# Attention: copying a unit's output out of PSUM in the round of its last value products

## The chip, the cores and the metric

The kernel runs on one core of a Trainium2 chip. The metric is the device time of one execution in microseconds (us), taken as the median of the runs of a kernel. The core has five engines with an instruction queue each: TensorE (PE in the profile; PEld is its loading of weights), VectorE (DVE), ScalarE (ACT), GpSimd (POOL) and SyncE (SP). They work through their queues in order and meet at semaphores.

## What is computed

The reference is one layer of a decoder over 1024 rows of width 1024: a gated mixer beside a sparse attention, an output projection, and a mixture of 32 experts of which each row takes four. The change touches the attention alone, whose core is this:

```python
def query_block(qb):
    s_c = einsum('bgrqd,bgcd->bgrqc', qblk, kc) * ATTN_SCALE - slopes * dist_c
    p_c = masked_softmax(s_c, dist_c >= 0)
    o_c = einsum('bgrqc,bgcd->bgrqd', p_c, vc)      # compressed keys
    ...
    o_s = einsum('bgrqm,bgqmd->bgrqd', p_s, vs)     # selected blocks
    ...
    o_w = einsum('bgrqk,bgkd->bgrqd', p_w, vw)      # sliding window
    return gblk[..., 0:1] * o_c + gblk[..., 1:2] * o_s + gblk[..., 2:3] * o_w
```

Eight heads of 64 columns lie in two groups of four. With 1024 rows there are 16 blocks of 64 keys and 16 are selected, so the branch of selected blocks is full causal attention.

## The kernel before

The program runs in stages that follow each other; at the end of the attention stage all engines meet at a barrier. The attention (`attend`) works on 32 units. Unit `n` is a tile of 128 queries (`n // 4`, eight tiles) and a position `j = n % 4` in both groups of heads, so two heads at a time. The later the tile, the more keys it sees.

A unit goes through these steps. PE multiplies queries by keys into PSUM banks 0 to 3 (`scores`, L842), in pieces of up to 512 keys. DVE adds the position bias, writes the scores to SBUF and takes the row minima of negated scores (`negate_scores`, L977). ACT takes the exponentials and their sums (`exp_rows`, L911). DVE makes the coefficients, gate over sum, in three small operations (`coefficients`, L990 to L992), and scales the rows of the selected branch itself (L999); POOL scales those of the window and of the compressed keys (L794). PE transposes the scaled rows in groups of two key tiles into PSUM banks 4 to 6 (`transpose_rows`, L860). ACT copies each group to SBUF (L920) and DVE the last group, that of the compressed keys (L1009). PE multiplies them by the values and sums a unit in PSUM bank 7 (`weigh_values`, L878). DVE copies the sum out into `qT_all` (`keep_out`, L1015).

The order is written out by hand as a list of rounds (`attention_rounds`). A round has up to two pieces of scores of unit `n` and the transposes of all or half the groups of unit `n - 2`; units of the first three query tiles take one round, later ones two. The lists `weighed`, `coefs` and `outs` of a round come from rounds ahead of it: groups are weighed one round after their transposes, coefficients are made one round after a unit's last piece, and a unit's output is copied two rounds after its last transposes, so one round after its last value products. Every engine runs over the same list. In a round PE does scores, value products, transposes; ACT does its copies, then exponentials; DVE does output copies, minima, coefficients, and the copy of the last group.

Bank 7 holds one unit at a time: the first value product of a unit waits on `s_y`, which DVE's output copy of the unit before it raises, and the output copy waits on `s_pv` for the last value product of its unit.

Of the kernel before, what the change touches and what calls it, by code (L numbers as in the profile page):

```python
# [16 lines left out]
REP = HEADS // KV_GROUPS  # L17
# [623 lines left out]
def first_window_tile(qt):  # L641
    return max(0, qt - WIN_TILES)


def score_pieces(qt):


    low = SEQ - (qt + 1) * P
    banks = []
    for k0 in range(0, (qt + 1) * P, 512):  # L650
        n = min(512, (qt + 1) * P - k0)
        banks.append([(B_SLC, k0, k0, n, low + k0, k0 + n == (qt + 1) * P)])
    first = first_window_tile(qt) * P
    edge = P if qt >= WIN_TILES else 0
    n = (qt + 1) * P - first - edge
    banks.append([(B_WIN, WIN0 + edge, first + edge, n, low + first + edge, not edge)])
    last = [(B_CMP, CMP0, 0, NCP, DIST_C + qt * NCP, True)]
    if n + NCP <= 512 and not edge:
        return banks[:-1] + [banks[-1] + last]
    if edge:  # L660
        last = [(B_WIN, WIN0, first, P, DIST_E, True)] + last
    return banks + [last]
# [7 lines left out]
def key_groups(qt):  # L670

    tiles = [(B_SLC, kt, kt * P) for kt in range(qt + 1)]
    first = first_window_tile(qt)
    tiles += [(B_WIN, kt, WIN0 + (kt - first) * P) for kt in range(first, qt + 1)]
    return [tiles[i:i + 2] for i in range(0, len(tiles), 2)] + [[(B_CMP, 0, CMP0)]]


def attention_rounds():


    rounds = []
    for n in range(UNITS + LAG):
        pieces = [(n, i) for i in range(len(score_pieces(n // REP)))] if n < UNITS else []
        m = n - LAG
        groups = [(m, i) for i in range(len(key_groups(m // REP)))] if m >= 0 else []
        parts = 1 if len(pieces) == 2 else 2
        for i in range(parts):
            upto, now = (i + 1) * len(groups) // parts, i * len(groups) // parts
            rounds.append(Round(pieces[2 * i:2 * i + 2], groups[now:upto]))
    rounds += [Round([], []), Round([], [])]  # L690
    for here, there, after in zip(rounds, rounds[1:], rounds[2:]):
        there.weighed = here.groups
        there.coefs = [n for n, i in here.pieces if i == len(score_pieces(n // REP)) - 1]
        after.outs = [n for n, i in here.groups if i == len(key_groups(n // REP)) - 1]
    return rounds


# [8 lines left out]
def attend(nc, ctx, sem, psum, s_cmpw, s_kk, kk, w2, pos, w_out, k_attn, ident, qT_all, kT_all, misc, w_uv, b_gate_up, b_down, bias_d):  # L706
# [30 lines left out]
    by_unit = lambda tile, j: tile[:].rearrange("p (g j b) -> p g j b", g=2, b=3)[:, :, j, :]  # L737

    rounds = attention_rounds()
    a_no = {s: n for n, s in enumerate(s for r in rounds for s in r.pieces)}  # L740
    g_no = {s: n for n, s in enumerate(s for r in rounds for s in r.groups)}
# [188 lines left out]
    def _(dve):  # L930
# [14 lines left out]
        def negate_q(qt):  # L945

            nc.vector.tensor_tensor(qn[qt % 2][:], qT_all[:, :, qt * P:(qt + 1) * P],
                                    bc_last(tab[:, T_NEG:T_NEG + REP], P), ALU.mult).then_inc(s_qn, 1)
# [15 lines left out]
        def negate_scores(n, i):  # L964

            qt, j = divmod(n, REP)
            at = a_no[n, i]
            dve.wait_ge(s_sc, at + 1)
            col = 0
            for b, s0, k0, m, d0, ends in score_pieces(qt)[i]:  # L970
                again = any(b == e[0] for piece in score_pieces(qt)[:i] for e in piece)
                if again:
                    dve.wait_ge(s_neg, at)
                for g in range(2):
                    h = g * REP + j
                    low = nmax[qt % 2][:, h * 3 + b:h * 3 + b + 1]
                    last = nc.vector.tensor_tensor_reduce(score[n % (LAG + 1)][g][:, s0:s0 + m],  # L977
                                                          psA[at % 2][g][:, col:col + m], tab[:, d0:d0 + m],
                                                          2.0 ** -(h + 1), low if again else 1e20, ALU.add, ALU.min,
                                                          low)  # L980
                col += m
            last.then_inc(s_neg, 1)

        def coefficients(n):
            qt, j = divmod(n, REP)
            c = by_unit(coef[qt % 2], j)
            dve.wait_ge(s_ea, 6 * n + 6)
            if n >= 2 * REP:
                dve.wait_ge(s_sl, 4 * (n - 2 * REP + 1))
            ch.link(nc.vector.tensor_scalar(c, by_unit(sums[qt % 2], j), 1e-30, None, ALU.max))  # L990
            ch.link(nc.vector.reciprocal(c, c))
            nc.vector.tensor_tensor(c, c, gates[:, qt, :].rearrange("p (g j b) -> p g j b", g=2, b=3)[:, :, j, :],  # L992
                                    ALU.mult).then_inc(s_cf, 1)
            dve.wait_ge(s_cf, 2 * n + 1)
            b, c0, m = branches(qt)[0]
            for g in range(2):
                col = (g * REP + j) * 3 + b
                rows = score[n % (LAG + 1)][g][:, c0:c0 + m]
                last = nc.vector.tensor_scalar(rows, rows, coef[qt % 2][:, col:col + 1], None, ALU.mult)  # L999
            last.then_inc(s_cf, 1)  # L1000

        def copy_group(n, i):
            at = g_no[n, i]
            tiles = key_groups(n // REP)[i]
            m, cols = NCP if tiles[0][0] == B_CMP else P, 2 * P * len(tiles)
            dve.wait_ge(s_tp, at + 1)
            if at >= KEPT_GROUPS:
                dve.wait_ge(s_pv, at + 1 - KEPT_GROUPS)
            nc.vector.tensor_copy(pT[at % KEPT_GROUPS][0:m, 0:cols], psT[at % PSUM_GROUPS][0:m, 0:cols]).then_inc(s_ptd, 1)  # L1009

        def keep_out(n):

            qt, j = divmod(n, REP)
            dve.wait_ge(s_pv, g_end[n])
            nc.vector.tensor_copy(qT_all[:, j, qt * P:(qt + 1) * P], psO[:, j * P:(j + 1) * P]).then_inc(s_y, 1)  # L1015

        for r in rounds:
            for n in r.outs:
                keep_out(n)
            for n, i in r.pieces:  # L1020
                if n % REP == 0 and i == 0 and n // REP + 1 < TILES:
                    negate_q(n // REP + 1)
                negate_scores(n, i)
            for n in r.coefs:
                coefficients(n)
            for n, i in r.groups:
                if by_dve[g_no[n, i]]:
                    copy_group(n, i)
# [1084 lines left out]
```

## Time and profile before

| | |
|---|---|
| time, median of 3 runs | 2253.05 us (2251.99 to 2255.69) |
| the profiled execution | 2255.35 us, of which its span is 2253.4 us |
| PE busy in the span | 2162.0 us (96%) |
| DVE, ACT, POOL busy in the span | 1066.7 us, 327.7 us, 849.2 us |
| attention, first minima to the end of the stage | 344.3 to 592.0 us |
| PE, DVE, ACT, POOL busy there | 233.55, 184.31, 182.60, 132.89 us |
| the 32 output copies (L1015) | 8.8 us on DVE |

Busy time is what an engine spends in instructions, waits not counted. An idle gap ahead of an instruction is put down to the semaphore that came last. Ends of matmuls are modelled, so a group may seem to overlap the next by some hundredths of a microsecond. Start times count from the start of the span.

### The profile page before, as it was taken

To read this page: it belongs to the slowest core of one execution; us is meant where nothing else is said; L and a number is where in the kernel's file an instruction comes from. 1 tells how busy PE (TensorE), PEld (TensorE's weight loads), DVE (VectorE), ACT (ScalarE), POOL (GpSimd) and SP (SyncE) were. 2 spreads that over 40 slices of the span, in tenths; PEclk is the share of its full clock that TensorE was granted. 3 is DMA by queue.
4 is the path that set the end of the run, shared out by engine and by line. 5 is a ranking of instruction groups with operands and counts; after the bars stand their busy time and mean duration, and the time that the engine had idled before them with its cause. 6 is when DMAs were issued, how large, how long until landed. Compare 5 with 4: busy or idle time off the path is not lost.

```text
span 2253.4 us, 80527 instructions
## 1 busy us (share of the span) xinstructions
PE 2162.0 (96%) x31685; PEld 1364.2 (61%) x31685; DVE 1066.7 (47%) x3575; ACT 327.7 (15%) x919; POOL 849.2 (38%) x1660
## 2 busy tenths in 40 slices
PE   6999998899999899999999999999999999999995
PEld 3777876677544456566765656566665565655553
DVE  2454228787356444444444444444444444444444
ACT  0000007777311000000000000000000000000002
POOL 2010105555224543434343434344434444444333
PEclk9999998999999999999999999999999999999998
DMA  9531043000326776676768585877969988989996
GB/s 320 197 134 66 1 128 83 1 2 2 119 103 234 288 281 247 229 271 219 278 208 297 194 307 185 316 247 254 374 232 372 385 292 309 385 302 396 396 393 216
DMA packets 177599, 521.82 MB, mean 232 GB/s; under 512 B 28232, under 2 KB 57296, under 8 KB 177360
## 3 DMA queue, kind: packets, MB, share of 16 engines
q1 hardware_dynamic: 143472, 479.09, 56.2%
q0 software_dynamic: 33360, 39.96, 8.5%
q8 instruction: 99, 1.62, 0.3%
q14 instruction: 76, 0.62, 0.1%
q10 hardware_dynamic: 592, 0.53, 0.1%
HBM read 486.08 MB, written 33.34 MB: 231 GB/s over the span
## 4 chain that ended last, share of the span: by engine, by line
PE 60%; DMA 10%; POOL 1%; issue 1%; SPq 1%; DVE 1%; ACT 0%; ACTq 0%; POOLq 0%; DVEq 0%
PE psum L1721 37%; PE psum L1733 19%; DMA w_ring<-in_w_gate_up 5%; PE psum L1258 4%; DMA w_ring<-in_w_down 2%; DMA x_rows<-y_out,scalars_i 1%; POOL slot_list L1213 0%; SPq L1588 0%; DMA x_gathered<-h_rows,scalars_i 0%; DMA x<-x_rows 0%; PE psum L1267 0%; SPq L1626 0%; DMA slot_list<-pairs,slot 0%; PE psum L1276 0%; DMA out_rows<-res 0%
## 5 line engine op out<-in xcount | busy, mean ns | idle before, releaser
L1721 PE MATMUL psum<-w_ring,xT 128*32 128x320 f32 (+1 forms) x18304 | 1016.3, 380 | 4.5 <-DVE xT L1795 4.5
L1721 PEld LDWEIGHTS psum<-w_ring,xT 128*32 128x32 f32 x18304 | 601.8, 110 | 407.3 <-DVE xT L1795 5.4
L1733 PE MATMUL psum<-w_ring,actT 128*32 128x256 f32 x9152 | 524.6, 381 | 8.9 <-DMA w_ring<-in_w_down 6.6
L1733 PEld LDWEIGHTS psum<-w_ring,actT 128*32 128x32 f32 x9152 | 300.1, 110 | 192.5 <-DMA w_ring<-in_w_down 9.9
L1662 POOL TENSOR_TENSOR scalars<-scalars 128x1 f32<-128x1 f32 x575 | 108.8, 189 | 691.0 <-DVE xT L1795 559.1
L1781 DVE TENSOR_TENSOR glu<-psum,expert_bias 128x160 f32<-128x160 f32 (+1 forms) x286 | 83.2, 291 | 482.4 <-PE psum L1721 482.2
L1775 ACT ACTIVATE glu<-glu 128x160 f32<-128x160 f32 (+1 forms) x286 | 88.7, 310 | 1403.2 <-DVE glu L1783 1391.0
L1679 POOL DMA_INDIRECT x_rows<-y_out,scalars_i x142 | 228.0, 1606 | 46.7 <-issue 46.4
L1670 POOL DMA_INDIRECT x_gathered<-h_rows,scalars_i x144 | 153.3, 1064 | 81.5 <-issue 79.4
L794 POOL TENSOR_SCALAR scores<-scores,coef 128x64 f32<-128x64 f32 (+5 forms) x128 | 132.7, 1052 | 126.9 <-DVE coef L992 126.7
L1803 DVE TENSOR_TENSOR psum<-psum,expert_bias 128x256 f32<-128x256 f32 x143 | 61.8, 432 | 230.7 <-PE psum L1733 230.7
L911 ACT ACTIVATE scores<-scores,nmax 128x64 f32<-128x64 f32 (+8 forms) x192 | 114.5, 607 | 3.5 <-DVE nmax L977 3.5
L1807 DVE SCALAR_TENSOR_TENSOR y_out<-psum,scalars,gate_q 128x256 f32<-128x256 f32 x143 | 69.2, 484 | 53.3 <-DMA x_rows<-y_out,scalars_i 38.7
L1791 DVE STREAM_TRANSPOSE actT<-lin 128x160 f32<-128x160 f32 (+1 forms) x286 | 89.2, 312 | 10.0
L1789 DVE SCALAR_TENSOR_TENSOR lin<-lin,glu 128x160 f32<-128x160 f32 (+1 forms) x286 | 83.6, 292 | 12.9 <-ACT glu L1775 2.5
L329 POOL TENSOR_TENSOR vms<-vms,eps 128x8 f32<-128x8 f32 x8 | 5.6, 706 | 215.5 <-DVE vms L582 215.5
L977 DVE CUSTOM_DVE_ANT_0 scores<-psum,attn_tables 128x512 f32<-128x512 f32 (+4 forms) x192 | 79.8, 460 | 12.5 <-PE psum L842 12.1
L1638 POOL DMA_DIRECT2D slot_rows<-slot_list x128 | 67.3, 540 | 43.7 <-issue 43.7
L860 PE MATMUL psum<-ident,scores 128*128 128x128 f32 (+1 forms) x592 | 80.3, 282 | 1.8 <-POOL scores L794 0.8
L878 PE MATMUL psum<-probT,misc 128*64 128x128 f32 x1056 | 71.6, 282 | 10.2 <-DVE qT_all L1015 9.8
L1784 DVE TENSOR_TENSOR lin<-psum,expert_bias 128x160 f32<-128x160 f32 (+1 forms) x286 | 81.1, 284 | 0.0
L920 ACT COPY probT<-psum 128x512 f32<-128x512 f32 (+1 forms) x136 | 69.9, 580 | 62.1 <-PE psum L860 62.1
(249 smaller groups left out, 1903.1 us busy)
## 6 DMA issues: line engine op xcount, KB each, us to landing
w_ring<-in_w_gate_up SPq DMA_DIRECT2D x128, 1280.0 KB, 7.7
w_ring<-in_w_down SPq DMA_DIRECT2D x128, 1024.0 KB
w_ring<-in_w_gate_up SPq DMA_DIRECT2D x128, 768.0 KB, 8.8
ada_then_cmp_in<-in_w_ada SPq DMA_DIRECT2D x16, 1024.0 KB, 6.1
ada<-in_w_ada SPq DMA_DIRECT2D x8, 1024.0 KB, 5.6
xt<-in_x SPq DMA_DIRECT2D x8, 512.0 KB, 7.0
w_uv_then_w_out<-in_w_in SPq DMA_DIRECT2D x4, 1024.0 KB, 10.3
x_rows_in<-in_x SPq DMA_DIRECT2D x8, 512.0 KB, 4.1
```

What stands on the lines that cost most here:

```text
L794: nc.gpsimd.tensor_scalar(rows, rows, coef[qt % 2][:, col:col + 1], None, ALU.mult).then_inc(s_sl, 1)
L911: nc.scalar.activation(rows, rows, ACT.Exp, scale=-1.0, bias=nmax[qt % 2][:, col:col + 1], accum_out=sums[qt % 2][:, col:col + 1]).then_in ...
L1258: last = nc.tensor.matmul(psO[n], mix, wo[:, k, n * 512:(n + 1) * 512], start=(k == 0), stop=(k == KD - 1))
L1662: nc.gpsimd.tensor_tensor(tick[:], zero[:], zero[:], ALU.add).then_inc(s_steps, 1)
L1670: nc.gpsimd.indirect_dma_start(xg[:], None, h2_q, bass.IndirectOffsetOnAxis(ap=ids_x[:], axis=0), bounds_check=4 * (SEQ + BLK) - 1, oob_is ...
L1679: nc.gpsimd.indirect_dma_start(x1_q, bass.IndirectOffsetOnAxis(ap=ids_y[:], axis=0), y_out[:], None, compute_op=ALU.add).then_inc(s_ysc, 16)
L1721: last = nc.tensor.matmul(psU[h][j * BLK:(j + 1) * BLK, :], xT[:, k, :], w[:, j], start=(k == 0), stop=(k == KD - 1))
L1733: last = nc.tensor.matmul(psO[m * BLK:(m + 1) * BLK, :], actT[h][:, i, :], w[:, m * Q:(m + 1) * Q], start=(k == 0), stop=(k == KD - 1))
L1775: nc.scalar.activation(glu[:, 0:n], glu[:, 0:n], ACT.Gelu_apprx_sigmoid).then_inc(s_gate[h], 1)
L1781: nc.vector.tensor_tensor(glu[:, 0:n], psU[h][:, 0:2 * n:2], b_e[at][:, first:end:2], ALU.add).then_inc(s_gated, 1)
L1789: nc.vector.scalar_tensor_tensor(lin[h][:], lin[h][:], 1.0, glu[:, 0:n], ALU.add, ALU.mult).then_inc(s_gated, 1)
L1791: nc.vector.transpose(actT[h][:].rearrange("p k q -> p (k q)"), lin[h][:]).then_inc(s_actT[h], 1)
```

## The change

The output copy of a unit is listed one round earlier, in the round in which PE does the unit's last value products, and within DVE's round it stands behind the minima and ahead of the coefficients. The list of rounds loses one of its two empty rounds at the end.

```diff
-    rounds += [Round([], []), Round([], [])]
-    for here, there, after in zip(rounds, rounds[1:], rounds[2:]):
+    rounds.append(Round([], []))
+    for here, there in zip(rounds, rounds[1:]):
         there.weighed = here.groups
         there.coefs = [n for n, i in here.pieces if i == len(score_pieces(n // REP)) - 1]
-        after.outs = [n for n, i in here.groups if i == len(key_groups(n // REP)) - 1]
+        there.outs = [n for n, i in here.groups if i == len(key_groups(n // REP)) - 1]
...
         for r in rounds:
-            for n in r.outs:
-                keep_out(n)
             for n, i in r.pieces:
                 if n % REP == 0 and i == 0 and n // REP + 1 < TILES:
                     negate_q(n // REP + 1)
                 negate_scores(n, i)
+            for n in r.outs:
+                keep_out(n)
             for n in r.coefs:
                 coefficients(n)
```

The order of PE, ACT, POOL and SP stays as it was. On DVE, in the rounds of units 12 to 15 (fourth query tile), the rows from a round's coefficients to the next round's minima stood like this before (`qT_all` takes the output, `coef` the coefficients, `probT` the transposed probabilities):

```order
L990 TENSOR_SCALAR coef<-sums 128x2x3 [waits rows_scaled,rows_exp]
L991 RECIPROCAL coef<-coef 128x2x3 [waits dve_chain2]
L992 TENSOR_TENSOR coef<-coef,gates 128x2x3 [waits dve_chain2]
L999 TENSOR_SCALAR scores<-scores,coef 128x384 [waits coef_ready]
L999 TENSOR_SCALAR scores<-scores,coef 128x384
L1015 COPY qT_all<-psum 128x128 [waits out_ps]
L977 ISA scores,nmax<-psum,attn_tables 128x64 [waits scores_ps]
```

and in the changed kernel, at the same place of DVE's queue, like this:

```order
L1015 COPY qT_all<-psum 128x128 [waits out_ps]
L990 TENSOR_SCALAR coef<-sums 128x2x3 [waits rows_scaled,rows_exp]
L991 RECIPROCAL coef<-coef 128x2x3 [waits dve_chain2]
L992 TENSOR_TENSOR coef<-coef,gates 128x2x3 [waits dve_chain2]
L999 TENSOR_SCALAR scores<-scores,coef 128x384 [waits coef_ready]
L999 TENSOR_SCALAR scores<-scores,coef 128x384
L977 ISA scores,nmax<-psum,attn_tables 128x64 [waits scores_ps]
```

The copy of the same unit stands five rows earlier, ahead of its round's coefficients. At the end of the stage, where no scores are left, DVE's queue read before:

```order
L1009 COPY probT<-psum 64x256 [waits out_ps,probT_ps]
L990 TENSOR_SCALAR coef<-sums 128x2x3 [waits rows_scaled,rows_exp]
L991 RECIPROCAL coef<-coef 128x2x3 [waits dve_chain2]
L992 TENSOR_TENSOR coef<-coef,gates 128x2x3 [waits dve_chain2]
L999 TENSOR_SCALAR scores<-scores,coef 128x1024 [waits coef_ready]
L999 TENSOR_SCALAR scores<-scores,coef 128x1024
L1015 COPY qT_all<-psum 128x128 [waits out_ps]
```

and in the changed kernel:

```order
L1009 COPY probT<-psum 64x256 [waits out_ps,probT_ps]
L1015 COPY qT_all<-psum 128x128 [waits out_ps]
L990 TENSOR_SCALAR coef<-sums 128x2x3 [waits rows_scaled,rows_exp]
L991 RECIPROCAL coef<-coef 128x2x3 [waits dve_chain2]
L992 TENSOR_TENSOR coef<-coef,gates 128x2x3 [waits dve_chain2]
L999 TENSOR_SCALAR scores<-scores,coef 128x1024 [waits coef_ready]
L999 TENSOR_SCALAR scores<-scores,coef 128x1024
```

Here the copy of unit 29 stands ahead of the coefficients of unit 31, the last ones; the copies of units 30 and 31 stand where they stood.

## Rows read from the trace of the kernel before

**Rows 1.** Busy time by stretch: start:end, us, PE, PEld, DVE, ACT, POOL, clock, DMA

```profile
344.30:592.00 247.70, 233.55 (x2277) 171.61 (x2278) 184.31 (x743) 182.60 (x520) 132.89 (x133) 0.97 0.06 15
...
372.00:392.00 20.00, 20.00 (x192) 14.32 (x188) 19.22 (x82) 18.36 (x64) 15.43 (x18) 1.00 0.01 2
```

**Rows 2.** Waits of PE in attention: who waited for whom, us, times, longest

```profile
PE psum L878 <- DVE qT_all L1015: 9.8, 14, 1.7
PE psum L842 <- DVE nmax L977: 2.4, 2, 1.9
```

**Rows 3.** Timeline of PE, unit 13: start, us, engine, line, operation, [idle before]

```profile
400.40 0.44 PE L878 MATMUL psum<-probT,v_cmp 64*64 64x128 f32 x4
...
401.79 0.44 PE L842 MATMUL psum<-k_cmpT,q_negated 64*128 64x64 f32 x4
403.81 1.09 PE L878 MATMUL psum<-probT,misc 128*64 128x128 f32 x16 [1.58 <-DVE qT_all L1015]
```

**Rows 4.** Timeline of DVE in the same rounds

```profile
401.52 0.17 DVE L990 TENSOR_SCALAR coef<-sums 128x6 f32<-128x6 f32 x1
...
403.39 0.28 DVE L1015 COPY qT_all<-psum 128x128 f32<-128x128 f32 x1
...
405.75 0.42 DVE L1009 COPY probT<-psum 64x256 f32<-64x256 f32 x1 [1.80 <-PE psum L860]
```

**Rows 5.** Timeline of ACT in the same rounds

```profile
401.46 1.07 ACT L920 COPY probT<-psum 128x512 f32<-128x512 f32 x2 [1.65 <-PE psum L860]
```

**Rows 6.** Timeline of PE where no wait stands between scores and products

```profile
443.03 0.34 PE L842 MATMUL psum<-k_cmpT,q_negated 64*128 64x64 f32 x4
443.43 1.53 PE L878 MATMUL psum<-probT,misc 128*64 128x128 f32 x24
```

**Rows 7.** Timelines of PE and POOL in the early units

```profile
365.44 0.66 PE L878 MATMUL psum<-probT,misc 128*64 128x128 f32 x8 [0.99 <-DVE qT_all L1015]
...
374.69 1.31 PE L860 MATMUL psum<-ident,scores 128*128 128x128 f32 x10
...
371.51 3.53 POOL L794 TENSOR_SCALAR scores<-scores,coef 128x256 f32<-128x256 f32 x4 [1.14 <-DVE coef L992]
```

**Rows 8.** Timelines of ACT and PE at the end of the stage

```profile
573.63 2.04 ACT L920 COPY probT<-psum 128x512 f32<-128x512 f32 x4
...
576.70 3.16 PE L878 MATMUL psum<-probT,misc 128*64 128x128 f32 x32 [1.72 <-DVE qT_all L1015]
579.79 2.23 PE L860 MATMUL psum<-ident,scores 128*128 128x128 f32 x12
...
585.54 1.97 PE L878 MATMUL psum<-probT,misc 128*64 128x128 f32 x32
587.43 1.81 PE L860 MATMUL psum<-ident,scores 128*128 128x128 f32 x12
```

**Rows 9.** PE by stretch: start:end, us, PE busy, granted clock, DMA share, GB/s

```profile
402.00:404.00 2.00, 0.42 (x8) 1.00 0.00 0
...
578.00:579.00 1.00, 1.00 (x13) 0.50 0.00 0
```

**Rows 10.** Timelines: last products on PE, coefficients and closing copy on DVE

```profile
353.61 0.69 PE L878 MATMUL psum<-probT,v_cmp 64*64 64x128 f32 x4
...
353.58 0.17 DVE L990 TENSOR_SCALAR coef<-sums 128x6 f32<-128x6 f32 x1
...
355.81 0.42 DVE L1009 COPY probT<-psum 64x256 f32<-64x256 f32 x1 [0.99 <-PE psum L860]
...
393.72 0.43 PE L878 MATMUL psum<-probT,v_cmp 64*64 64x128 f32 x4
...
394.03 0.15 DVE L990 TENSOR_SCALAR coef<-sums 128x6 f32<-128x6 f32 x1
```

**Rows 11.** Timeline at the end of the stage, DVE and SP's queue

```profile
590.90 0.29 DVE L1015 COPY qT_all<-psum 128x128 f32<-128x128 f32 x1 [1.20 <-PE psum L878]
591.78 0.35 SPq L1136 DMA_DIRECT2D x_rows_in<-in_x  x1
```

## The prediction

> **What bounds the kernel now.** The page's slices come first: TensorE (PE) is nine tenths busy nearly everywhere, so the change can pay only where PE stands still. The attention stage runs from the first score reduction at 344.3 us to the last output copy at about 591.2 us [rows 11], and there the table by stretch says PE is busy 233.55 of 247.70 us, which leaves 14.15 us idle. VectorE (DVE) is busy 184.31 us of the same stretch, and 19.22 of 20 us between 372 and 392 [rows 1]. Next comes the list of waits on PE for that stage. Its first row is the operation that the change moves: the value products (L878) waited 9.8 us in 14 pieces for DVE's output copy (L1015), against 2.4 us for score minima in two pieces at the stage's start [rows 2]. The reader is to see two things: PE is the bound of this stage, and most of its idle time has the moved copy behind it.
>
> Then I read one such wait closely, among units 12 to 15, on both sides. On PE a unit's last products end at 400.40 + 0.44 = 400.84 us, the next scores, on the compressed keys, end at 401.79 + 0.44 = 402.23, and the next unit's products start only at 403.81, after 1.58 us of waiting [rows 3]. On DVE the minima are done and the coefficients begin at 401.52; the output copy comes behind them at 403.39, although what it reads was complete at 400.84 [rows 4]. The copy is late because of its place in DVE's queue, not because of its data.
>
> **What the change removes, adds and moves.** It removes and adds no instruction: 32 copies stay 32 copies of about 0.28 us. In a unit's closing round, the copy leaves its place behind coefficients, row scaling and (in short units) the copy of the last probabilities, and stands ahead of the coefficients. Nothing is issued by it but one semaphore increment, no DMA, and no other queue is moved.
>
> *Term 1, the waits.* In the round of [rows 3, 4] the copy would run at 401.52, ending about 401.80, before PE is through with its scores at 402.23. What is late next is ScalarE's copy of the first probabilities: two of them take 1.07 us from 401.46, so the first is there at about 402.0 [rows 5]. That too is before 402.23, so PE goes on at once and all of the 1.58 us is saved. The 14 waits are 9.8 us. From that I take off the handover that also stands between scores and products where nothing is waited for: 443.03 + 0.34 = 443.37 to 443.43, so 0.06 us [rows 6], times 14, 0.8 us.
>
> One wait may not be saved whole. The 0.99 us at 365.44 lies ahead of the stretch where DVE is nearly full, so DVE and GpSimd (POOL), which scales rows as DVE hands it coefficients, will not get ahead with PE. In the round at 374.69 the ten transposes take 1.31 us, and the last two of them, on the compressed keys, start after about eight tenths, at about 375.7; POOL has finished their rows at 371.51 + 3.53 = 375.04 [rows 7]. So PE can come about 0.65 us earlier there, not 0.99; off with 0.3 us. Its bounds are 0 and 0.99 kept. Term 1 is 9.8 - 0.8 - 0.3 = 8.7 us.
>
> *Term 2, the clock.* The longest wait, 1.72 us, ends at 576.70. From 578 the granted clock is 0.50, which is the level of 1.2 GHz [rows 9]. The 32 value products at 576.70 take 3.16 us and the 12 transposes behind them 2.23; the same groups one unit later take 1.97 and 1.81 [rows 8]. That is 5.39 - 3.78 = 1.61 us. With the copy ahead of the coefficients, PE finds its output bank free at 574.98 (four probability copies began at 573.63, so the first is there by then [rows 8]) and does not stop; I count the 1.61 us as saved. Its other end is 0: at 402 to 404 PE stood still 1.58 us and the clock stayed at 1.00 [rows 9], so a wait alone does not decide it. I take the full value because the fall comes right behind the one longer wait.
>
> The Trainium skill (TensorE: Matmul & The Clock Gate, "Loop structure matters more than you think") says that copying results out of PSUM on VectorE does not cool TensorE, since the next products follow at once. By that rule the fall would have nothing to do with this copy, term 2 would be 0 and the sum 8.7. Here PE did wait for the copy, and the trace shows the fall behind it; so I hold the rule against the sum as a rival and not as the forecast.
>
> *Term 3, the new wait on DVE.* The copy now waits for products of its own round, and behind it in DVE's queue stand the coefficients, which POOL's scaling and the row scaling wait for, and the copy of the last probabilities. I compared the end of the last products with the start of the coefficients in each of the 30 rounds that have both. In three of them the products end later: 353.61 + 0.69 = 354.30 against 353.58 in the first, 393.72 + 0.43 = 394.15 against 394.03 in the last, 1.14 us in the three together [rows 10]; in the other 27 they end earlier, and the copy finds its data ready. The largest stall, 0.72 us, is hidden: DVE waits 0.99 us for PE's transposes ahead of the copy at 355.81 that closes this round [rows 10]. The other two, 0.42 us, hold back coefficients that PE's transposes want a round later; behind the first of these two the coefficients of the next round wait for ScalarE anyway. I cost all three at 0; with no cover they are 1.1 us. Everything else on DVE is an exchange of order: coefficients start some 0.2 us later, and the next head 0.2 us earlier.
>
> *What lies behind.* SyncE's first load of the next stage is issued at 591.78, right after the last copy at 590.90 + 0.29 = 591.19 [rows 11]. No work of the later stages begins inside attention, so a shorter attention moves all of it forward whole.
>
> *Sum.* 8.7 + 1.6 - 0 = 10.3 us. The profiled execution took 2255.35 us (span 2253.4 and 1.95 outside it) and would take 2245.0; it stands 2.3 above the median of 2253.05, from which I get 2242.8 us, or 0.46% less.
>
> **The rivals.** *The clock falls anyway,* in the tail or at another place that the shift makes: 8.7 us, 2244.4. For it: 402 to 404 shows that gap length alone does not decide. Against it: the fall at 577 stands behind the longest wait of the stage's full-speed part.
>
> *Another engine takes over.* With the copy early, PE is released by ScalarE or DVE instead: ScalarE's margin in [rows 5] is only 0.2 us, and in 372 to 392 it is busy 18.36 of 20 us [rows 1]. If half of term 1 comes back as waits for probabilities or minima, the gain is 4.3 + 1.6 = 5.9 us, 2247.2. If nearly all comes back, or the later stages swallow it, the time stays at 2253. Against it: where the large waits lie, DVE itself has idle time, such as the 1.80 us ahead of the copy at 405.75 [rows 4].
>
> *Slower.* The new wait on DVE decides. If the earlier PE changes the margins so that products end after the minima in all units, each unit holds back coefficients and thereby POOL and the next transposes. At the largest stall seen, 0.72 us, 30 units give 21.6 us, less 10.3 saved: 2264.4. It turns slower from 10.3 / 30 = 0.34 us a unit. Against it: 27 of 30 margins are positive, and an earlier PE makes them larger.
>
> **How the numbers follow.** Forecast as summed: 0.62, and by itself 2241 to 2244.3. Clock falls anyway: 0.16. Half returns: 0.10. No change: 0.07. Slower: 0.04. A gain beyond 13 us (a term of the early rounds that I have not seen): 0.01. A measurement here can tell about 0.2%, 4.5 us, from no change; so faster takes 0.62 + 0.16 + 0.10 + 0.01 = 0.89, same 0.07, slower 0.04. The range runs from 2240.0, for term 1 whole and 2 us of spread between runs, to 2247.3, past the rival in which half returns; about 0.15 is left outside.
>
> **What would show it.** In the changed profile the copy L1015 starts before the coefficients L990 of its round; the list of PE's waits no longer has 9.8 us for it, but under 1 us; PE idles 5 to 6 us in attention; the last copy ends near 581 us instead of 591.2; and the clock stays at 1.00 between 560 and the stage's end. DVE shows a new wait of L1015 for L878 of at most 1 us besides the two in the tail that are there already. The forecast is wrong if new waits on PE for L920, L977 or L794 together pass 3 us, or if a shorter attention is followed by a longer remainder.

## The result and the profile after

The changed kernel takes 2240.92 us (median of 5 runs, 2238.45 to 2243.60) against 2253.05 for the kernel before (median of the 5 runs beside it). The ratio is 0.994, with an interval of 0.9928 to 0.9952: 2239.5 us, between 2236.8 and 2242.2. It is faster, by 13.5 us by the ratio, where 10.3 were forecast. The forecast of 2242.8 lies just above the interval, and the ratio's 2239.5 lies 0.5 us below the range's low end of 2240.0; the median itself lies 0.9 above that end.

The waits of PE in the attention stage, read over the same stage as [rows 2] (who waited for whom, us, times, longest):

```profile
PE psum L842 <- DVE nmax L977: 2.4, 2, 1.9
PE psum L860 <- POOL scores L794: 1.0, 2, 0.8
PE psum L842 <- DVE v_cmp L958: 0.6, 1, 0.6
```

The 9.8 us for the output copy are gone. Of new waits the list has only 0.2 us for POOL (L794; 0.8 us in one piece before, 1.0 in two now), so no other engine has taken the copy's place. The timeline of PE, then that of DVE, in the round that answers to [rows 3, 4]:

```profile
397.89 0.43 PE L878 MATMUL psum<-probT,v_cmp 64*64 64x128 f32 x4
398.26 1.09 PE L860 MATMUL psum<-ident,scores 128*128 128x128 f32 x8
399.28 0.44 PE L842 MATMUL psum<-k_cmpT,q_negated 64*128 64x64 f32 x4
399.65 1.09 PE L878 MATMUL psum<-probT,misc 128*64 128x128 f32 x16
...
399.01 0.29 DVE L1015 COPY qT_all<-psum 128x128 f32<-128x128 f32 x1
399.22 0.16 DVE L990 TENSOR_SCALAR coef<-sums 128x6 f32<-128x6 f32 x1
```

The products end at 398.32, the copy runs at 399.01 and is over before PE is through with its scores, and the next products begin 0.37 us after the start of those scores instead of 2.02. At the end of the stage, by stretch of PE (start:end, us, PE busy, granted clock, DMA share, GB/s):

```profile
566.00:570.00 4.00, 3.89 (x48) 1.00 0.01 4
570.00:574.00 4.00, 4.00 (x52) 1.00 0.00 0
```

And the timeline of SyncE's queue, where the next stage begins:

```profile
577.94 0.35 SPq L1136 DMA_DIRECT2D x_rows_in<-in_x  x1
```

No half clock stands in the tail now. To compare stages I count from the first scores matmul to SyncE's first load of the next stage. Before that is 591.78 - 342.13 = 249.65 us, after 577.94 - 341.29 = 236.65: 13.0 us less. What lies behind it took 2253.4 - 591.78 = 1661.6 us before and 2239.9 - 577.94 = 1662.0 after, so the later stages moved forward whole. By stretch of the whole stage (start:end, us, busy PE, PEld, DVE, ACT, POOL, clock, DMA), before and then after:

```profile
342.13:591.78 249.65, 234.26 (x2288) 172.15 (x2288) 186.42 (x745) 182.60 (x520) 132.68 (x128) 0.97 0.07 18
```

```profile
341.29:577.94 236.65, 231.24 (x2288) 169.84 (x2288) 186.39 (x745) 182.49 (x520) 133.83 (x128) 0.97 0.08 19
```

PE idles 5.41 us instead of 15.39, and its busy time is 3.0 us less: part of that is the half clock, the rest is waiting that the modelled ends of matmuls count as work, as term 1 of the account below shows. DVE does the same 186.4 us of work.

Where the gain falls is read from the starts of units' last value products (`probT,v_cmp`), counted from the first scores:

| stretch | before | after | gained | forecast |
|---|---|---|---|---|
| first scores to unit 2 | 19.85 | 19.47 | 0.38 | 0 |
| unit 2 to 9 | 31.74 | 31.04 | 0.70 | 0.63 |
| unit 9 to 13 | 30.59 | 25.70 | 4.89 | 4.59 |
| unit 13 to 29 | 148.08 | 144.47 | 3.61 | 1.82 |
| unit 29 to the next stage | 19.39 | 15.97 | 3.42 | 3.27 |

The forecast's column is its own reckoning by place: the listed waits (4.83 and 2.30 us in the third and fourth row), less 0.06 us each, less the 0.3 us in the second row, with the 1.61 us of the clock in the last.

### The profile page after: what moved, and what is told of

Its sections match the earlier page's. It is cut to its first block, busy times and chain, and to the rows that moved or that the text cites. A ratio compares the mean times of both kernels' runs of the same rounds, so it can differ in the third digit from the quotient of the medians.

```text
span 2239.9 us, 80527 instructions
## 1 busy us (share of the span) xinstructions
PE 2158.4 (96%) x31685; PEld 1366.2 (61%) x31685; DVE 1066.7 (48%) x3575; ACT 327.6 (15%) x919; POOL 850.4 (38%) x1660
## 4 chain that ended last, share of the span: by engine, by line
PE 62%; DMA 9%; POOL 1%; issue 1%; SPq 1%; DVE 0%; ACT 0%; POOLq 0%; DVEq 0%; ACTq 0%
PE psum L1721 38%; PE psum L1733 19%; DMA w_ring<-in_w_gate_up 5%; PE psum L1258 4%; DMA w_ring<-in_w_down 2%; POOL slot_list L1213 1%; SPq L1588 0%; DMA x_gathered<-h_rows,scalars_i 0%; DMA x<-x_rows 0%; PE psum L1267 0%; SPq L1626 0%; DMA slot_list<-pairs,slot 0%; DMA x_rows<-y_out,scalars_i 0%; PE psum L1276 0%; DMA out_rows<-res 0%
## 5 line engine op out<-in xcount | busy, mean ns | idle before, releaser
L794 POOL TENSOR_SCALAR scores<-scores,coef 128x64 f32<-128x64 f32 (+5 forms) x128 | 133.8, 1061 | 115.0 <-DVE coef L992 114.8
L842 PE MATMUL psum<-kT_all,q_negated 64*128 64x512 f32 (+3 forms) x384 | 73.0, 499 | 2.9 <-DVE nmax L977 2.4
```

Source lines behind the costliest of these rows:

```text
L794: nc.gpsimd.tensor_scalar(rows, rows, coef[qt % 2][:, col:col + 1], None, ALU.mult).then_inc(s_sl, 1)
```

## The experiments

The stage's length is exact enough for what a single run cannot tell: the changed kernel gave 236.65 and, once more, 236.49 us, while what lies behind the stage scattered from 1661.3 to 1666.9 us over all profiles.

**Behind the coefficients.** One part of the change alone: the lists are moved by a round, the place ahead of the coefficients is not taken.

```diff
+            for n in r.coefs:
+                coefficients(n)
             for n in r.outs:
                 keep_out(n)
-            for n in r.coefs:
-                coefficients(n)
```

> The output copies are listed one round earlier, as in the changed kernel, but stand behind the round's coefficients instead of ahead of them. Stage length is taken from the first scores matmul (L842) to the first load of the next stage in SyncE's queue: 249.65 us before, 236.65 changed. Theory (the copy's place ahead of the coefficients pays, since PE is released before its scores end): in units of two rounds the copy again ends when coefficients and row scaling are through, about 1.9 us later, so PE's waits for it return: 8 to 10 us of waits, a stage of 248.5 to 250, time as before. Rival (one round earlier is enough): most waits gone, stage under 243.

Stage 590.14 - 341.33 = 248.81 us, ratio to before 0.9988 (0.9975 to 1.0001). In the list of PE's waits:

```profile
PE psum L878 <- DVE qT_all L1015: 9.5, 14, 1.7
```

All 14 waits are back. The round alone gives 0.8 of the stage's 13.0 us; the place ahead of coefficients and row scaling is the change.

**Ahead of the minima.** The same lists, with the copy one step further ahead.

```diff
+            for n in r.outs:
+                keep_out(n)
             for n, i in r.pieces:
                 ...
                 negate_scores(n, i)
-            for n in r.outs:
-                keep_out(n)
             for n in r.coefs:
```

> The output copies are listed one round earlier and stand at the head of the round, ahead of the minima, so DVE waits there for the round's value products before it does anything else. Theory (a wait on DVE is paid where DVE has no slack, and it costs what products end later than the first scores, 1.8 us near 400 and 2.6 us near 533 in the kernel before): 8 units of one round pay some 1.4 us each, the units of two rounds some 0.5 to 1.5; the stage gets longer than before, 252 to 270 us, PE's new waits are for minima (L977). Rival (a wait of DVE for products is free in this place too): 237 to 239 us.

Stage 600.78 - 338.72 = 262.06 us, ratio 1.0065 (1.0047 to 1.0083): slower than before. The waits of DVE (344 to 592 us), then those of PE in the whole stage:

```profile
DVE qT_all L1015 <- PE psum L878: 56.0, 30, 2.9
...
PE psum L842 <- DVE nmax L977: 16.9, 36, 1.9
```

Here the copy does reach DVE before its data, in 30 rounds, and PE pays for it in minima: 16.9 us where the changed kernel has 2.4. So the mechanism of the slower rival exists; it shows one place further ahead than the change goes. Behind one of these waits for minima the clock falls as well, although no product waits for a copy (PE's timeline, then PE by stretch):

```profile
397.71 0.44 PE L842 MATMUL psum<-k_cmpT,q_negated 64*128 64x64 f32 x4 [1.38 <-DVE nmax L977]
```

```profile
398.00:400.00 2.00, 2.00 (x21) 0.60 0.00 0
```

**Only unit 29, and every unit but 29.** The lists of before, with a part of the units put into a list `early` that is copied out ahead of the coefficients.

```diff
-        after.outs = [n for n, i in here.groups if i == len(key_groups(n // REP)) - 1]
+        done = [n for n, i in here.groups if i == len(key_groups(n // REP)) - 1]
+        there.early = [n for n in done if n == 29]
+        after.outs = [n for n in done if n not in there.early]
...
+            for n in r.early:
+                keep_out(n)
             for n in r.coefs:
                 coefficients(n)
```

> The kernel before, with the copy of unit 29 alone in the new place. Theory (the half clock behind the 1.72 us wait belongs to that wait): wait and fall both go, stage 249.65 - 3.4 = 246.2 us, granted clock 1.00 from 560 us to the stage's end. Rival (the clock falls whatever the copy does): the wait alone goes, 247.9 us, and stretches of 0.50 stay in the tail.

Stage 589.64 - 343.31 = 246.33 us, 3.3 less than before, and no half clock in the tail: the theory's number. It owes something to luck, since the two waits of 1.58 us near 405 and 413 stayed and no fall came behind the second, as it did in four other profiles.

> The copy in the new place for every unit but 29. Theory (wait and clock go together, and the rest of the stage gains 9.6 us by itself): a wait of about 1.8 us for L1015 and a half clock behind it stay in the tail, stage 249.65 - 9.6 = 240.0 us. Rival (the fall depends on when the wait falls, not on its length): the wait stays but the clock does not fall, 238.4 us. If the gain of the other units were the listed waits alone, less a handover of 0.06 us each, it would be 7.4 us and the stage 242.3.

Stage 579.84 - 341.58 = 238.26 us: the rival's number. The wait stands in the tail as it did before, and the clock does not fall behind it. The products take 1.97 us against 3.16 in [rows 8]:

```profile
566.39 1.97 PE L880 MATMUL psum<-probT,misc 128*64 128x128 f32 x32 [1.72 <-DVE qT_all L1017]
```

So the wait's length alone does not decide the fall.

**Only units 13 to 28,** to see what the many short waits are worth (`13 <= n < 29` in the edit above).

> The copy in the new place for units 13 to 28 only. Read from the start of the last value products of unit 13 to those of unit 29: 148.08 us in the kernel before (424.31 to 572.39), where the list shows 8 waits of 2.30 us in all. As the prediction reckoned (listed waits less a handover of 0.06 us each): 1.8 us saved, 146.3. If the listed waits are the whole price: 2.3 saved, 145.8. If the list understates them, and start to start is the measure (scores on compressed keys to next products take 0.26 to 0.27 us where nothing is late, 0.34 to 0.83 in these 16 rounds): 3.6 saved, 144.5.

Of PE's timeline, the last products of units 13 and 29:

```profile
424.06 0.44 PE L880 MATMUL psum<-probT,v_cmp 64*64 64x128 f32 x4
...
568.54 0.44 PE L880 MATMUL psum<-probT,v_cmp 64*64 64x128 f32 x4
```

That is 144.48 us, 3.6 less than before, where the list has 2.30 us of waits. Start to start is the measure, and the prediction's deduction of 0.06 us a wait had the wrong sign.

**A stall on DVE.** The changed kernel, with three dummy copies behind each output copy (`ch.link` makes each wait for the one ahead of it).

```diff
             for n in r.outs:
                 keep_out(n)
+                for _ in range(3):
+                    ch.link(nc.vector.tensor_copy(spare[:], tab[:, 0:P]))
```

> The changed kernel with three copies of constants, one after the other, put behind each output copy and ahead of the coefficients: a stall of 0.8 to 1.0 us a unit on DVE that serves nothing. Stage of the changed kernel: 236.65 us. Prediction's slower rival (a stall here is paid in every unit, above 0.34 us a unit the change loses): 32 units, 262 to 268 us. Theory (units of two rounds have idle time on DVE that takes it up, only the 8 units of one round between 360 and 392 pay): 242 to 245 us. If all of it is hidden: 237.

Three copies take 0.77 us, 378.84 to 379.61 on DVE's timeline:

```profile
378.84 0.73 DVE L1026 COPY spare<-attn_tables 128x128 f32<-128x128 f32 x3
379.61 0.17 DVE L991 TENSOR_SCALAR coef<-sums 128x6 f32<-128x6 f32 x1
```

The stage is 581.12 - 338.50 = 242.62 us, 6.0 more than without them, the theory's case; the time is 2250.46 us, ratio 0.9977 (0.9967 to 0.9988), still below the kernel before. By the units' last products, 3.84 us of it lie between units 2 and 9, 0.67 between 9 and 13, 0.52 between 13 and 29, and 0.9 behind unit 31's last products, where three dummy copies stand between the last output copy and the barrier. So a stall of 0.77 us costs on average 0.55 us in each of the seven rounds where DVE is full, 0.17 in each of the next four, and 0.03 us in each of the sixteen from 13 to 29.

**The kernel before once more, and PE kept busy in the tail's wait.**

> The kernel before once more, for the scatter of the stage and the clock of its tail. Theory (wait of 1.72 us and half clock come together): 249.65 us within 0.5, with the stretch of 0.50 behind the wait. Rival (the fall depends on when the wait comes, as the run with all units but 29 suggests): the same wait, and in some profiles no fall, 248.0 us.

Stage 590.90 - 341.68 = 249.22 us. The list has the same 9.8 us in 14 pieces, but the half clock stands elsewhere, behind a wait of 1.59 us that ended at 410.69; the 1.72 us wait in the tail has none behind it. By stretch of PE:

```profile
412.00:413.00 1.00, 1.00 (x7) 0.51 0.00 0
413.00:414.00 1.00, 1.00 (x7) 0.50 0.00 0
576.00:577.00 1.00, 0.00 (x0) 1.00 0.00 0
577.00:578.00 1.00, 0.55 (x10) 1.00 0.00 0
```

From unit 9 to 13 it needs 32.23 us instead of 30.59, and the tail 1.6 less than in the first profile. The same two numbers came with units 13 to 28 alone.

In the next kernel, made from the kernel before, PE gets transposes of the identity where it would wait for the copy of unit 29; nothing reads them.

```diff
             wait_copied(pe, at)
+            if i == 0 and n == 30:
+                pe.wait_ge(s_neg, len(a_no))
+                for _ in range(12):
+                    nc.tensor.transpose(psA[0][0][:, 0:P], ident[:], ident[:])
             if i == 0 and n:
                 pe.wait_ge(s_y, n)
```

> The kernel before, with 12 transposes of the identity, which nothing reads, on PE in the place where it waits 1.72 us for the copy of unit 29. From the last products of unit 29 to those of unit 31 the stretch took 18.02 us with the half clock, 16.41 without, 14.62 without wait. Theory (a fall needs PE standing still): no half clock in the tail, 16.4 to 16.6 us. Rival (the fall is of the tail's mix of work): a stretch of 0.50 stays, about 18 us. A single profile without a fall is weak evidence, since some profiles of the kernel before have none here either.

From unit 29's last products to unit 31's it took 16.31 us, with no half clock there; the half clock of this profile lay at 413 to 417, behind a wait of the kind that stayed. It agrees with the theory but proves little, as the text on record says.

**A longer wait in the tail,** in the kernel before, by eight dummy copies on DVE ahead of the copy of unit 29.

> The kernel before, with eight copies of constants, one after the other, on DVE ahead of the copy of unit 29: PE's wait there gets longer, from 1.72 to some 3.6 us. Theory (a standstill brings the half clock in some executions, and a longer one more surely): the clock is at 0.50 behind this wait, and the stretch from unit 29's last products to unit 31's is 16.41 + 1.9 + 1.6 = 19.9 us. Rival (the fall comes by chance of timing alone): no fall, 18.3 us.

The wait came out longer than planned, 5.30 us, and the clock fell while PE still stood:

```profile
579.00:580.00 1.00, 0.00 (x0) 0.61 0.00 0
580.00:581.00 1.00, 0.00 (x0) 0.50 0.00 0
```

The stretch from unit 29 to unit 31 is 22.16 us; the 19.9 on record was for a wait of 3.6. The same profile has a half clock at 412 too.

**PE kept busy at the stage's start.** Both kernels run PE at half clock for some 13 us, from 2 to 3 us after the first scores on, where PE waits for its first minima. In the changed kernel most of that waiting was filled with transposes of the identity.

```diff
+        def busy(times):
+            for _ in range(times):
+                nc.tensor.transpose(psT[0][:, 0:P], ident[:], ident[:])
...
+            busy(4)
             pe.wait_ge(s_hT, 2)
...
+            busy(4)
             pe.wait_ge(s_cmp, 1)
...
+            if at in (2, 5):
+                busy(15 if at == 2 else 3)
             if at >= 2:
                 pe.wait_ge(s_neg, at - 1)
...
+            if at == 0:
+                busy(6)
```

> The changed kernel with transposes of the identity, which nothing reads, given to PE where it waits at the start of the stage (4 and 4 ahead of the compressed keys and values, 15, 3 and 6 in the first rounds). In the profiles the granted clock is 0.50 from about 2 us after the first scores for some 12 us. Theory (that fall follows PE's standing still there, as in the tail): the clock stays at 1.00, PE's work there takes some 5 us less, of which the other engines leave 2 to 4: stage 232.5 to 234.5 us. Rival (the clock falls there whatever PE does, or DVE, ScalarE and POOL bound these rounds): 236 to 237.5.

> The kernel with transposes of the identity on PE at the stage's start, timed beside the changed kernel. Its stage was 233.78 us against 236.65. Theory (work behind the stage follows as it stands): 2 to 3 us less than the changed kernel in the time too, about 0.1%, near what the comparison can tell. Rival (something behind gives it back): same time as the changed kernel, with a remainder longer by as much.

> The changed kernel once more, for the scatter of stage and remainder and for a comparison with the kernel that keeps PE busy at the stage's start. Theory: stage 236.65 us within 0.5, no wait of PE for L1015 and no half clock after the stage's first 20 us, ratio to before 0.993 to 0.996. Rival (the first profile was a lucky one): a stage over 238 us.

The stage is 576.11 - 342.33 = 233.78 us and, again, 233.77. By stretch of PE in the first of the two profiles (start:end, us, PE busy, granted clock, DMA share, GB/s):

```profile
346.00:358.00 12.00, 10.63 (x107) 1.00 1.04 217
```

The same stretch of PE in the kernel before, at a clock of 0.50:

```profile
346.00:358.00 12.00, 10.77 (x68) 0.50 1.04 218
```

The stage is 2.8 us shorter than the changed kernel's. Timed beside the kernel before alone, it gave 2241.32 us, ratio 0.9938 (0.9921 to 0.9955). Timed side by side, the changed kernel gave 2242.87 us, ratio 0.9943 (0.9930 to 0.9956), and this one 2240.33, ratio 0.9928 (0.9915 to 0.9942). The difference of 2.5 us has the expected size, but the two intervals overlap: that it beats the changed kernel in the time is likely and not settled.

## Why the prediction was right or wrong

**The bound and the cause** were right. PE bounds the stage, the moved copy stood behind most of its idle time, and its place in DVE's queue was the reason: with the round alone moved, 9.5 us of waits come back.

**Term 1** was too small, 8.7 us where about 11.0 came (the gains from unit 2 to the next stage, less the 1.6 us of the clock), and this is the step that failed: "From that I take off the handover that also stands between scores and products where nothing is waited for: 443.03 + 0.34 = 443.37 to 443.43, so 0.06 us [rows 6], times 14, 0.8 us." Those 0.06 us were not a handover but the visible end of a wait. In the kernel before, the round of [rows 6] took 0.40 us from scores to products; the same round of the changed kernel shows what it takes when nothing is late:

```profile
435.32 0.34 PE L842 MATMUL psum<-k_cmpT,q_negated 64*128 64x64 f32 x4
435.59 1.53 PE L878 MATMUL psum<-probT,misc 128*64 128x128 f32 x24
```

The products start 0.27 us after the scores, 0.07 ahead of the scores' modelled end. So the list starts counting a wait 0.07 us late, and does not show waits of 0.13 us, as the one in this round, at all. In the 16 rounds of units 14 to 29 the distances sum to 7.89 us before and 4.28 after. The difference of 3.61 us is the whole gain of that stretch, where the list has 2.30 and the prediction reckoned 1.82. The run with units 13 to 28 alone gives the same 3.6 us. This is 1.8 of the 2.7 us by which the stage gained more than forecast: 0.5 us that was taken off eight listed waits, and 1.3 that the list itself lacks.

**The 0.3 us off the early wait** came out in the sum, by luck: 0.70 us came from units 2 to 9, where 0.63 were reckoned. The mechanism was right, that DVE and POOL do not get ahead with PE there, but place and size were not. The wait itself gave back 1.05 us, start to start (1.32 us from scores to products before, 0.27 now). The same round lost 0.61 of it at once: 0.18 ahead of the products that need DVE's copy of the last probabilities, and 0.43 in the transposes that need POOL's rows:

```profile
363.94 0.44 PE L878 MATMUL psum<-probT,v_cmp 64*64 64x128 f32 x4
364.31 1.16 PE L860 MATMUL psum<-ident,scores 128*128 128x128 f32 x8
365.64 0.41 PE L860 MATMUL psum<-ident,scores 128*64 128x128 f32 x2 [0.18 <-POOL scores L794]
```

So the loss came in the round of the wait itself and not at 374.69, where the prediction reckoned it. Three short waits of 0.05 to 0.14 us in later rounds, which the list does not show, came back as well and made up for the difference.

**Term 2** had the right size and too simple a cause. The 1.61 us came back in the tail, and from unit 2 to unit 31's last products every half clock stood behind a wait of PE, or in it: a wait for the copy in the kernels that keep such waits, a wait for minima in the run ahead of the minima. But the same wait of 1.72 us was followed by a fall in two profiles (the kernel before, and behind the coefficients) and by none in three (all units but 29, units 13 to 28, the kernel before again). Of the seven profiles that keep the two waits of 1.58 us near 403 and 411, four had the fall behind the second of them (the kernel before again, units 13 to 28, busy tail, longer wait). So "the clock falls anyway" did not come true for the changed kernel, and its argument, that gap length alone does not decide, is what the runs show. That the one fall of the profile before stood in the tail, where the prediction priced it, was chance; both profiles of the kernel before have one fall behind such a wait, at the same cost, and the changed kernel has none of these waits. What decides between the places stays open. The Trainium skill's rule that a copy out of PSUM does not cool TensorE (TensorE: Matmul & The Clock Gate, "Loop structure matters more than you think") holds in the changed kernel, where the products follow at once; where PE waited for the copy, six of eight profiles show a fall.

**Term 3** held. DVE's new wait came in three rounds up to 400 us, 1.2 us in all, where 1.14 in three was reckoned, and PE starts no later behind any of them:

```profile
DVE qT_all L1015 <- PE psum L878: 1.2, 3, 0.9
```

It came once more in the tail, 1.20 us ahead of the coefficients of unit 31, which the prediction had not reckoned with. There too it is hidden, since these coefficients wait another 0.60 us for ScalarE's exponentials.

The rival's price, every microsecond of DVE's stall on the path in every unit, did not hold: 0.77 us in each of 32 units would be 24.6 us, and 6.0 came.

**The range** missed by the same step: it was laid around a term that was 2.3 us short, 1.8 of it between units 13 and 29, with 2 us for scatter. A further 0.38 us lies ahead of unit 2, where the half clock at the stage's start ended earlier in the profile after than in that before. That is chance and not the change: the kernel before, once more, took 19.43 us there. The stretch after the stage was as forecast.

## What to carry to other kernels

When a trace models the ends of matmuls, price a handover by the distance from start to start and compare it with a round in which nothing is late, since the list of waits misses the short ones and the first part of each. A copy that frees a buffer belongs in its engine's queue at the earliest place where its data are, in nearly every round, already there: one step later cost 12 us here, one step earlier 25. A wait on an engine that is not the bound costs mostly in the rounds where that engine is full, here 0.55 us against 0.03 for the same stall.

## What the runs showed of the hardware that was not expected

A fall of TensorE's clock to 1.2 GHz is not tied to one gap. Of the eight profiles with waits of 1.58 to 1.72 us in the same places, two had it behind the last wait, four behind one near 411, and two had none; a fall behind such a wait cost about 1.6 us. In one run it came behind a wait of 1.38 us, for minima. At the stage's start it came in all twelve profiles in which PE waited there unfilled, and in neither of the two with PE kept busy.
